# Sum of squares for the norms of a hybrid block: channel chunks added on VectorE in float32, one matmul per statistic

## The edit

The squares are made in float32. One chunk's squares go straight into an accumulator (SACC), each further chunk's into one of two buffers (SQF), and VectorE adds them up one after the other; the last add writes the total in bfloat16 (SSUM, one buffer). One matmul then sums the total over the partitions. Before, an eight-chunk statistic had four adds of pairs in bfloat16 and four matmuls, and a four-chunk statistic four matmuls and no add. To make room, three small constants move into other tiles' memory.

```diff
-        SQ = sb("SQ", [128, 8, MT], BF16)
+        SQF = [sb(f"SQF{i}", [128, MT], F32) for i in range(2)]
+        SACC = [sb(f"SACC{i}", [128, MT], F32) for i in range(2)]
+        SSUM = [sb(f"SSUM{i}", [128, MT], BF16) for i in range(1)]
...
-        Z = sb("Z", [128, 4, MT + 4], F32)
+        Z = sb("Z", [128, 4, MT + 2], F32)
...
+        BSF = YA[:, 0, :].rearrange("p (c i) -> p c i", c=4)
...
+        ONE1 = VH[:, 2, 0:64]
...
         def rms_stats(src, src_keys, n, ones):
             bank = alloc_bank()
-            if n == 8:
-                for j in range(4):
-                    for c in (2 * j, 2 * j + 1):
-                        S.add("act", lambda e, c=c: e.activation(out=SQ[:, c, :], in_=src[:, c, :], func=AF.Square),
-                              reads=[src_keys[c]], writes=[("SQ", c)], prio=0)
-                    S.add("dve", lambda e, j=j: e.tensor_tensor(out=SQ[:, 2 * j, :], in0=SQ[:, 2 * j, :],
-                                                                in1=SQ[:, 2 * j + 1, :], op=ALU.add),
-                          reads=[("SQ", 2 * j), ("SQ", 2 * j + 1)], writes=[("SQ", 2 * j)], prio=0, dur=0.42)
-                    pe_group(bank, [(PS[bank][:, :], ones[:, :], SQ[:, 2 * j, :], j == 0, j == 3)],
-                             reads=[("SQ", 2 * j), ("const",)], prio=0)
-            else:
-                for c in range(n):
-                    S.add("act", lambda e, c=c: e.activation(out=SQ[:, c, :], in_=src[:, c, :], func=AF.Square),
-                          reads=[src_keys[c]], writes=[("SQ", c)], prio=0)
-                    pe_group(bank, [(PS[bank][:, :], ones[:, :], SQ[:, c, :], c == 0, c == n - 1)],
-                             reads=[("SQ", c), ("const",)], prio=0)
+            ai = nxt("sacc", 2)
+            acc, akey, tot, tkey = SACC[ai], ("SACC", ai), SSUM[0], ("SSUM", 0)
+            for c in range(n):
+                if c == 0:
+                    sq, skey = acc, akey
+                else:
+                    qi = nxt("sqf", 2)
+                    sq, skey = SQF[qi], ("SQF", qi)
+                S.add("act", lambda e, c=c, sq=sq: e.activation(out=sq[:, :], in_=src[:, c, :], func=AF.Square),
+                      reads=[src_keys[c]], writes=[skey], prio=0)
+                if c == 0:
+                    continue
+                dst, dkey = (tot, tkey) if c == n - 1 else (acc, akey)
+                S.add("dve", lambda e, sq=sq, dst=dst: e.tensor_tensor(
+                    out=dst[:, :], in0=acc[:, :], in1=sq[:, :], op=ALU.add),
+                    reads=[akey, skey], writes=[dkey], prio=0)
+            pe_group(bank, [(PS[bank][:, :], ones[:, :], tot[:, :], True, True)],
+                     reads=[tkey, ("const",)], prio=0)
             slot = nxt("rs", 3)
             rstd_from_ms(RS[slot][:, :], PS[bank][:, :], [("ps", bank)], ("RS", slot), MT)
             return slot
```

More of the change, by code:

```diff
@@ L314, in build_program @@
         PRM = sb("PRM", [128, NPRM], F32)
-        BSF = sb("BSF", [128, 4, 128], F32)
         BIAS = sb("BIAS", [128, 4, 128], F32)
@@ L319, in build_program @@
         ONESE = sb("ONESE", [128, 128], BF16)
-        ONE1 = sb("ONE1", [128, 64], BF16)
         EPST = sb("EPST", [128, 1], F32)
@@ L340, in pcol @@
             return PRM[:, base + k:base + k + 1]
-        state = {"bank": 0, "rs": 0, "ct": 0, "t2": 0, "rl": 0}
+        state = {"sqf": 0, "sacc": 0, "bank": 0, "rs": 0, "ct": 0, "t2": 0, "rl": 0}
         def nxt(name, n):
@@ L674, in build_program @@
         S.add("sp", lambda e: e.dma_start(out=PRM[:, :], in_=prm_d), writes=[("prm",)], dma_key=("misc", 0), prio=0)
-        S.add("sp", lambda e: e.dma_start(out=BSF[:, :, :], in_=bsf_d), writes=[("bsf",)], dma_key=("misc", 1), prio=0)
+        S.add("sp", lambda e: e.dma_start(out=BSF, in_=bsf_d), writes=[("YA", 0)], dma_key=("misc", 1), prio=0)
         WSF = [RL[0][:, :].rearrange("p (h i) -> p h i", h=4), RL[1][:, :].rearrange("p (h i) -> p h i", h=4)]
@@ L685, in consts @@
             e.memset(ONESE[:, :], 1.0 / 512.0)
-            e.memset(ONE1[:, :], 1.0)
+            e.memset(ONE1, 1.0)
             return e.memset(EPST[:, :], EPS)
-        S.add("dve", consts, writes=[("const0",)])
+        S.add("dve", consts, writes=[("const0",), ("VH", 2)])
         S.add("dve", lambda e: e.tensor_copy(out=WST[:, 0:4, :], in_=WSF[0]),
@@ L697, in build_program @@
             for hh in range(2):
-                mms.append((PS[bank][64 * hh:64 * hh + 64, c * 128:(c + 1) * 128], ONE1[:, :],
+                mms.append((PS[bank][64 * hh:64 * hh + 64, c * 128:(c + 1) * 128], ONE1,
                             WST[:, 2 * c + hh, :], True, True))
-        pe_group(bank, mms, reads=[("WST",), ("const",)])
+        pe_group(bank, mms, reads=[("WST",), ("const",), ("VH", 2)])
         S.add("dve", lambda e: e.tensor_tensor(out=BIAS[:, :, :],
@@ L705, in build_program @@
               reads=[("ps", bank), ("const",)], writes=[("BIAS",)])
-        S.add("dve", lambda e: e.tensor_tensor(out=BIAS[:, :, :], in0=BIAS[:, :, :], in1=BSF[:, :, :], op=ALU.add),
-              reads=[("BIAS",), ("bsf",)], writes=[("BIAS",)])
+        S.add("dve", lambda e: e.tensor_tensor(out=BIAS[:, :, :], in0=BIAS[:, :, :], in1=BSF, op=ALU.add),
+              reads=[("BIAS",), ("YA", 0)], writes=[("BIAS",)])
         stage0(0)
```

## The computation

```python
def rmsnorm(x, g):
    y = x * lax.rsqrt(jnp.mean(x * x, axis=-1, keepdims=True) + EPS)
    return y * g

h = rmsnorm(x, norm1_g)                      # D = 1024 channels
p = einsum('bsd,de->bse', h, w_in)           # 2560 columns: B, C, x~ | u, v
y_a = B * causal_depthwise_conv(C * x~, conv_w)          # 512 channels
y_b = u * (W_s @ layernorm(v) + b)                       # 512 channels
y = concatenate([rmsnorm(y_a, g_a), rmsnorm(y_b, g_b)])
x = x + einsum('bse,ed->bsd', y, w_out)
h2 = rmsnorm(x, norm2_g)
a = relu(einsum('bsd,df->bsf', h2, w_up))    # 4096 columns
x = x + einsum('bsf,fd->bsd', a * a, w_down)
return rmsnorm(x, final_g)
```

## Where the time went without the edit

| | us |
|---|---|
| time, median of 3 runs (lowest to highest) | 1418.76 (1418.55 to 1419.46) |
| span of the profiled execution, slowest core | 1418.0 |
| TensorE matmul busy | 1336.8 (94%) |
| VectorE busy | 561.8 (40%), 915 instructions |
| ScalarE busy | 610.7 (43%), 1093 instructions |
| chain that ended last: TensorE's share | 90% |
| chain that ended last: VectorE's share | 4% |

### Profiler output for the unedited kernel

One profiled execution on the slowest core, in us unless ns is written; L12 is line 12 of the kernel. 1 busy time (PEld: TensorE's weight loads), 2 busy tenths in 40 slices (PEclk: granted clock), 3 DMA queues, 4 the chain that ended last, 5 costly groups with the idle time before them and its releaser, 6 DMA issues.

```text
span 1418.0 us, 18208 instructions; the slowest of 8 cores (1406.8 to 1418.0 us)
## 1 busy us (share of the span) xinstructions
PE 1336.8 (94%) x6384; PEld 602.9 (43%) x6384; DVE 561.8 (40%) x915; ACT 610.7 (43%) x1093; POOL 24.3 (2%) x54
## 2 busy tenths in 40 slices
PE   1689999999999899999999999999999989999996
PEld 0234444444444344444444444444444434444442
DVE  3156631302475743112257562131147564311215
ACT  2434553153564471432555354415356436143252
POOL 1100000000000000000000000000000000000000
PEclk9899999999999999999999999999999999999998
DMA  9999975652173212210336311121117221131003
GB/s 219 156 215 188 209 159 134 171 135 74 60 259 115 103 60 68 110 60 30 120 117 239 119 60 60 60 86 63 60 60 238 102 77 60 61 118 60 0 1 119
DMA packets 39241, 156.26 MB, mean 110 GB/s; under 512 B 2288, under 2 KB 15728, under 8 KB 33520
## 3 DMA queue, kind: packets, MB, share of 16 engines
q1 hardware_dynamic: 20432, 130.98, 26.1%
q0 software_dynamic: 18720, 24.12, 11.5%
HBM read 138.31 MB, written 40.89 MB: 126 GB/s over the span
## 4 chain that ended last, share of the span: by engine, by line
PE 90%; DMA 4%; DVE 4%; issue 2%; ACT 0%; POOL 0%; DVEq 0%; ACTq 0%; POOLq 0%
PE PS L356 90%; DMA RING<-w_in 4%; DVE ATY L445 1%; DVE HT L445 1%; DVE X L445 1%; DVE SQ L427 0%; DVE T L580 0%; ACT SQ L425 0%; POOL RING L372 0%; ACT RS L415 0%; DVE X L645 0%; ACT RS L417 0%; DVEq L253 0%; DVEq L297 0%; DVE X L608 0%
## 5 line engine op out<-in xcount | busy, mean ns | idle before, releaser
L356 PE MATMUL PS<-HT,RING 128*128 128x512 bf16 x3072 | 682.6, 380 | 12.7 <-DMA RING<-w_in 11.4
L356 PE MATMUL PS<-ATY,RING 128*128 128x512 bf16 x2560 | 573.3, 382 | 16.4 <-DVE ATY L445 15.9
L356 PEld LDWEIGHTS PS<-HT,RING 128*128 128x128 bf16 x3072 | 300.2, 98 | 375.0 <-issue 16.7
L645 DVE TENSOR_TENSOR X<-PS,X 128x512 f32<-128x512 f32 x256 | 176.8, 691 | 553.3 <-PE PS L356 553.2
L356 PEld LDWEIGHTS PS<-ATY,RING 128*128 128x128 bf16 x2560 | 251.5, 98 | 323.5 <-issue 27.6
L629 ACT ACTIVATE RL<-PS 128x512 f32<-128x512 f32 x256 | 151.9, 597 | 430.5 <-PE PS L356 429.9
L425 ACT ACTIVATE SQ<-X 128x512 bf16<-128x512 f32 x192 | 115.9, 625 | 147.9 <-DVE X L645 47.2
L632 ACT ACTIVATE ATY<-RL 128x512 bf16<-128x512 f32 x256 | 158.9, 630 | 19.8
L445 DVE SCALAR_TENSOR_TENSOR HT<-X,PRM,RS 128x512 bf16<-128x512 f32 x128 | 86.2, 746 | 72.4 <-ACT RS L417 72.1
L356 PE MATMUL PS<-RING,HT 128*128 128x512 bf16 x256 | 62.3, 398 | 15.4 <-DVE HT L445 15.4
L427 DVE TENSOR_TENSOR SQ<-SQ 128x512 bf16<-128x512 bf16 x96 | 40.6, 423 | 72.3 <-ACT SQ L425 72.3
(11 more groups left out here) (56 smaller groups left out, 337.3 us busy)
## 6 DMA issues: line engine op xcount, KB each, us to landing
RING<-sc_up SPq DMA_DIRECT2D x12, 2048.0 KB, 7.8
RING<-sc_dn SPq DMA_DIRECT2D x12, 2048.0 KB, 7.9
X<-xT SPq DMA_DIRECT2D x32, 512.0 KB, 12.5
oT<-X SPq DMA_DIRECT2D x32, 512.0 KB, 4.4
RING<-w_up POOLq DMA_DIRECT2D x4, 2048.0 KB, 18.7
sc_up<-RING SPq DMA_DIRECT2D x4, 2048.0 KB, 6.9
RING<-w_down POOLq DMA_DIRECT2D x4, 2048.0 KB, 16.4
sc_dn<-RING SPq DMA_DIRECT2D x4, 2048.0 KB, 9.5
```

What stands on the lines that cost most here:

```text
L356: ins = e.matmul(o, lhsT=l, rhs=r, start=st, stop=sp)
L645: S.add("dve", lambda e, dc=dc, bank=bank: e.tensor_tensor(out=X[xb][:, dc, :], in0=PS[bank][:, :], in1=X[xb][:, dc, :], op=ALU.add), read ...
```

## Expected

The prediction took TensorE to bound the kernel across the long stretches, except where it waits for VectorE's normalizations. Its terms summed as 1418.8 - 18 + 24 + 2 = 1427 us; it predicted 1426 us, between 1404 and 1446.

## Measured

Faster: a run takes 1.4% less time than it did.

The changed kernel takes 1400.48 us (median) against 1418.76 us: faster, ratio 0.9859 with a 95% interval of 0.9843 to 0.9874. By the ratio that is 20.0 us. The ratio compares only executions in which no die ran at a lower granted clock; two of the five of the changed kernel did (1436.57 and 1575.1 us), so its plain median lies above the median of the others, 1398.77 us. In a second comparison, beside the fifth experiment, it gave 0.9860 (0.9842 to 0.9878).

The account below looks back on a forecast made before the run.

Parts of the forecast that it names:

- What goes: On TensorE, 120 statistic matmuls removed: at most 25.7 us, of which 18 us count because some run during waits.
- What comes: On VectorE, 216 float32 adds replace 96 bfloat16 ones: 108 us more, 27 us for each of four groups.
- Nearly all of it lands in the 90 us: The added VectorE time falls mostly in 400 to 492 us and like stretches, where VectorE is already about 70% busy.
- TensorE's two waits in each group: Before the second tile's input projection and the output projections, waits for normalizations grow 3 to 4 us each, 24 us altogether.
- the tail: After the last matmuls, the change adds 2 us.
- The strongest way to the other side: Extra adds fill VectorE's gaps, waits grow only 2 us per group: about 1402 us; faster by over 0.2% got 0.29.

Follow-up runs that it names:

- the fifth experiment: The kernel before, its queue order kept, with the first three of each statistic's four matmuls cut from 512 to 32 columns: 1401.73 us, ratio 0.9878.

## Review

### Why the prediction was wrong

The forecast was 1426 us, slower than before; measured were 1400.48 us, faster by 20.0 us. The main cause of the measured outcome is TensorE's time for the 120 removed matmuls. Each takes 0.216 us from start to start in the dense stretches (72 in 15.70 us, the last one's 0.38 us drain taken off), so 25.9 us in all. Put back alone, in the changed kernel and with its order untouched, they take the time to 1421.03 us, 0.9998 of the kernel before, and the gain of 20 us is gone. Cut to 32 columns alone, in the kernel before and with its order untouched, they take off 17.3 us (1401.73 us) of the 22 us that the cut is worth, 120 x (0.216 - 0.03).

The Trainium skill, page "TensorE: Matmul & The Clock Gate", section "Wait — 56ns, not 53.3ns?", gives N / 2.4 GHz plus 2.5 ns from start to start, 215.7 ns at 512 columns, and this trace agrees with 0.216 us.

Point by point:

- *What goes: at most 25.7 us, of which 18 us count.* Right in kind and nearly in size: the matmuls put back cost 19.7 us, somewhat more than the 18. The prediction gave no working for 18 instead of 25.7, so the nearness is partly luck.
- *What comes: 216 float32 adds of at most 0.687 us, 108 us more on VectorE.* Right: 687 and 689 ns for one, 107.8 us in all. The Trainium skill, page "VectorE: DVE Perf Modes", section "The TRN2 errata", has (N + 151) / 0.96 GHz for such an add, 691 ns at 512 columns; the trace agrees within 4 ns.
- *Nearly all of it lands in the 90 us around the mixers and output projections, where VectorE is already busy for about 70%.* Right in part: from 400 to 492 us VectorE's busy time on core 0 rose from 62.92 to 78.97 us, 16 of the 27 us that came in each group; the rest falls before and after that stretch. At the end of that stretch, from 455 to 492 us, VectorE did become nearly full, 35.75 of 37 us instead of 26.84.
- *TensorE's two waits in each group grow by 3 to 4 us each, 24 us in all, and the tail by 2 us.* This is the step that failed. In the changed kernel with each statistic's matmul issued four times, the adds and the new order together cost nothing: ratio 0.9998 (0.9988 to 1.0007), where this term asked for 26 us. In the second group on core 0, TensorE's waits were 0.41 us (normalized X, input projection) and 1.76 + 2.60 us (mixer outputs, output projections) before; after, they were 2.18, 2.76 and 0.64 us, all for the normalized X. That is 0.8 us more instead of 7. The tail grew by 1.1 us (15.1 to 16.2 us from the last down-projection matmul's start to the end, core 0).

The error was to read a busy VectorE as a waiting TensorE, and to add the new work to the old waits. While VectorE added squares, TensorE had the 64 matmuls of an output projection ready, 13.8 us of work, and then the next 64. The adds went into time that VectorE had spent idle before. The kernel's scheduler also planned every queue again from the adds' durations: the waits for the mixers' norms went from 15.9 to 1.5 us, those for the normalized X grew from 15.4 to 32.0 us, and the sum of TensorE's waits for VectorE's norms and statistics, on the slowest core of each, rose by 3.2 us only (46.2 to 49.4). That the removed ATY waits paid for the added HT waits is read from these two traces, not tested by a run that holds one of them fixed.

How near the edge the change stands, two runs show that made the adds cheaper and dearer. With the same order throughout, VectorE's busy time was 602.7 us with bfloat16 adds, 657.2 us as changed, 759.0 us with the adds in eight pieces, at 0.9816, 0.9859 and 1.0239 of the time before. The first step, 6 us give or take 3, costs about 0.11 us for each us of VectorE, the second 0.53 us. The prediction charged 26 / 108 = 0.24 us, which is neither. The longer adds also lengthen the chain before each matmul, and the runs do not part this from mere occupation.

Of the 25.9 us about 8 did not arrive in the two profiled executions, and most of that went to TensorE's clock and not to waiting. An estimate from the starts of all matmuls, as means over the eight cores (a start that comes over 0.3 us late counts as idle time, a smaller delay as lower clock): the matmuls' own time at 0.216 us each fell by 25.9 us, idle time rose by 2.5 us (65.9 to 68.4), and what was lost at the lower clock rose by 5.4 us (6.8 to 12.2). That leaves 18.0 us, and the mean span of the cores fell by 18.1 us. Between 140 us and the tail the granted clock fell to its lower level 18 times on the eight cores before, and 36 times after: behind the wait for the second norm's result it fell in each of the three later groups on every core. In the second group on core 0 the 32 matmuls behind that wait took 8.62 us, the next 32 took 7.07 us. The prediction had no term for this.

The strongest way to the other side that the prediction named, adds in VectorE's gaps and waits that grow by only 2 us per group, gave 1402 us, close to the measured 1400.48 us. The adds did go into the gaps; the price behind it was in part the clock, which it did not name.

### What to carry to other kernels

Where one engine is the limit, first count the work that leaves it, and believe that number; then ask of the engine that takes the work over how much idle time it has between two moments at which the limiting engine has nothing else to do, not how busy it is in a stretch. Here the busy neighbour cost little as long as the limiting engine had ready work in its queue; a small dose in both directions (here cheaper adds and dearer adds, in the same order) shows how much room is left. Where a scheduler plans the queues from durations, hold the order fixed in at least one experiment: with the matmuls left out of the kernel before and the queues planned anew, TensorE stood for 7.3 us in the output projections of each of the three later groups, at places where the changed kernel does not wait. That run saved 16.6 us of the 25.9 us that were taken out, and alone it would not have decided for the true cause; with the matmuls cut to 32 columns and the order kept, 17.3 of 22 us were saved.

### What the runs showed of the hardware

The same work took different times in the same kernel by the granted clock. In the chain that ended last of the kernel before, core 0, the 55 matmuls from the start of the first output projection took 12.04 us in the second group and 13.73 us in the fourth:

```profile
472.19 12.04 PE PS L356 x55
...
1143.63 13.73 PE PS L356 x55
```

The windows view of these stretches on that core, clock in the third column from the end:

```profile
1139.70:1143.60 3.90, 2.07 (x16) 0.84 (x15) 3.84 (x7) 0.73 (x2) 0.00 (x0) 1.00 0.39 76
1143.60:1147.40 3.80, 3.77 (x11) 1.40 (x12) 3.13 (x6) 0.00 (x0) 0.00 (x0) 0.62 0.93 390
...
472.20:484.20 12.00, 12.00 (x56) 5.47 (x57) 7.14 (x12) 5.64 (x10) 0.00 (x0) 1.00 0.36 153
```

After a stretch in which TensorE was busy for 2.07 of 3.90 us the clock granted was 0.62 on average, part of the time at the lower of its two levels (1.2 instead of 2.4 GHz), and the difference is 1.69 us. Ahead of the second group's projections TensorE was busy for 2.14 of 3.90 us, and the clock stayed at 1.00. A wait can therefore cost more than its length, and not in every group nor on every core: the fourth group's output projections took 36.6 us on this core and 33.2 us on core 1, with the same matmuls and the same waits, 1.85 us ahead of them and 2.60 us within, on each.

With each add of 512 columns cut into eight of 64, a piece took 220 ns by its own record, but the eight together raised VectorE's busy time from 0.687 to 253.1 / 216 = 1.17 us for each sum, not to 1.76 us: adjacent instructions overlapped.
